# Attention heads taken between projection tiles, and expert choice spread over more tiles, in a four-layer float32 model

**Profile.** The page is one execution under the profiler, slowest core; times in us unless marked ns, Lnnn a source line. Parts: engine busy times, 40 slices in busy tenths (PEclk is TensorE's granted clock), DMA queues, the critical chain, the costliest instruction groups (busy, mean ns, idle before and its releaser), DMA issues.

```text
span 3263.9 us, 55475 instructions
## 1 busy us (share of the span) xinstructions
PE 3037.3 (93%) x19882; PEld 2727.4 (84%) x19882; DVE 2042.9 (63%) x3280; ACT 1616.6 (50%) x2892; POOL 18.8 (1%) x31
## 2 busy tenths in 40 slices
PE   7988998999899797999999999989899999999998
PEld 7977988997798666988999788877698899988886
DVE  3556554457545654698788555566459978865555
ACT  3434444446444424555777444443345567754444
POOL 0000000001000000000000000000000000000000
PEclk9989999999899867999999999997699999999999
DMA  5424554556355212444444555542144444445553
GB/s 189 156 72 134 184 179 133 182 162 65 104 187 183 91 52 90 148 156 159 143 143 140 168 189 192 188 153 88 52 150 153 154 153 139 143 154 188 191 191 124
DMA packets 129714, 475.24 MB, mean 146 GB/s; under 512 B 14495, under 2 KB 14495, under 8 KB 129200
## 3 DMA queue, kind: packets, MB, share of 16 engines
q1 hardware_dynamic: 126432, 460.38, 42.7%
q0 software_dynamic: 3152, 13.10, 2.4%
HBM read 472.30 MB, written 1.12 MB: 145 GB/s over the span
## 4 chain that ended last, share of the span: by engine, by line
PE 77%; DVE 16%; ACT 4%; issue 2%; DMA 1%; POOL 0%; DVEq 0%; ACTq 0%; SPq 0%; POOLq 0%
PE ps L1305 22%; PE ps L1306 22%; PE ps L1307 22%; DVE wl L712 5%; PE ps L1680 3%; ACT wh L315 1%; PE ps L1600 1%; PE ps L1601 1%; PE ps L1603 1%; DVE mh L1179 1%; DVE picks L1181 1%; DVE mh L1173 1%; PE ps L1602 1%; PE ps L1391 1%; DVE picks L1190 1%
## 5 line engine op out<-in xcount | busy, mean ns | idle before, releaser
L712 DVE TENSOR_TENSOR wl<-raw,wh 128x1024 fp32r<-128x1024 f32 x878 | 1075.8, 1225 | 979.0 <-ACT wh L315 974.7
L315 ACT ACTIVATE wh<-raw 128x1024 fp32r<-128x1024 f32 x878 | 930.1, 1059 | 1323.5 <-PE ps L1307 1315.1
L1305 PE MATMUL ps<-xh,wh 128*128 128x256 f32 x4496 | 1313.7, 292 | 99.5 <-DVE wl L712 39.9
L1306 PE MATMUL ps<-xl,wh 128*128 128x256 f32 x4496 | 1282.7, 285 | 0.0
L1307 PE MATMUL ps<-xh,wl 128*128 128x256 f32 x4496 | 1281.9, 285 | 0.0
L1305 PEld LDWEIGHTS ps<-xh,wh 128*128 128x128 f32 x4496 | 871.7, 194 | 132.2 <-issue 108.6
L1306 PEld LDWEIGHTS ps<-xl,wh 128*128 128x128 f32 x4496 | 873.3, 194 | 0.2
L1307 PEld LDWEIGHTS ps<-xh,wl 128*128 128x128 f32 x4496 | 871.8, 194 | 0.0
L1305 PE MATMUL ps<-wh,mh 128*128 128x512 f32 x1264 | 501.9, 397 | 14.7 <-DVE ml L724 14.7
L1306 PE MATMUL ps<-wl,mh 128*128 128x512 f32 x1264 | 497.5, 394 | 0.0
L1307 PE MATMUL ps<-wh,ml 128*128 128x512 f32 x1264 | 497.0, 393 | 0.0
(11 more groups left out here) (249 smaller groups left out, 2093.7 us busy)
## 6 DMA issues: line engine op xcount, KB each, us to landing
raw<-stream_dram SPq DMA_DIRECT2D x878, 512.0 KB, 3.3
arena<-bias_scratch POOLq DMA_DIRECT2D x16, 384.0 KB, 6.5
arena<-keys_dram POOLq DMA_DIRECT2D x2, 1024.0 KB, 5.9
arena<-ret_c_dram POOLq DMA_DIRECT2D x1, 1344.0 KB, 6.0
arena<-x_dram POOLq DMA_DIRECT2D x1, 1024.0 KB, 9.6
out_dram<-arena POOLq DMA_DIRECT2D x1, 1024.0 KB, 4.4
arena<-rg_w_dram POOLq DMA_DIRECT2D x2, 256.0 KB, 2.9
cst<-consts_dram POOLq DMA_DIRECT2D x1, 328.0 KB, 6.0
```

The source lines that it names most:

```text
L315: A(wh[b % 2][:, :, :], raw[:, b % 4, :].rearrange("p (a b) -> p a b", a=DB), ACT.Copy) \
L712: V.tensor_tensor(wl[b % 2][:, :, :], raw[:, b % 4, :].rearrange("p (a b) -> p a b", a=DB), wh[b % 2][:, :, :].bitcast(F32), ALU.subtract) ...
L1305: M(out_ap, lh, rh, start=first, stop=False, skip_group_check=skip)
L1306: M(out_ap, lh, rl, start=False, stop=False, skip_group_check=skip)
```

**Old kernel.**

| | before |
|---|---|
| time, median of three runs (lowest to highest) | 3260.24 us (3255.42 to 3260.68) |
| the profiled execution's own time | 3265.68 us |
| its span in the profile | 3263.9 us |
| mean granted TensorE clock | 0.949 |
| PE (TensorE matmul) busy | 3037.3 us, 93% |
| DVE (VectorE) busy | 2042.9 us, 63% |
| ACT (ScalarE) busy | 1616.6 us, 50% |
| the chain that ended last: PE, DVE, ACT | 77%, 16%, 4% |

**Task.**

```python
def second_block(x, ...):
    for l in range(2):
        proj = rms_norm(x, norm1_g[l]) @ w_in[l]     # q, k, v: 8 heads of 64; forget; conv; rnn; gate
        log_f = log_sigmoid(proj[..., F0:F1] + b_forget[l])
        y_att = forgetting_attention(q, k, v, log_f)
        y_conv = conformer_conv(proj[..., C0:C1], ...)   # a * sigmoid(gate), 31 taps, layer norm, silu
        y_rnn = rglru_block(proj[..., R0:R1], proj[..., G0:G1], ...)
        x = x + concatenate([y_att, y_conv, y_rnn], -1) @ w_out[l]
        x = x + peer(rms_norm(x, norm2_g[l]), ...)
    return rms_norm(x, final_g)

def forgetting_attention(q, k, v, log_f):
    cum = cumsum(log_f)
    logits = q @ k.T / sqrt(64) + cum[:, None] - cum[None, :]
    logits = where(key <= query, logits, -inf)
    return softmax(logits) @ v

def rglru_block(xr, gate_in, ...):
    xr = causal_dwconv(xr, conv_w, conv_b)           # 4 taps
    r, i = sigmoid(xr @ w_r + b_r), sigmoid(xr @ w_i + b_i)   # in blocks of 64
    log_a = -8 * r * softplus(-lam)
    return scan(exp(log_a), sqrt(-expm1(2 * log_a)) * i * xr) * gelu(gate_in)

def peer(xn, wq, k1, k2, u_tab, v_tab):
    q = xn @ wq                                      # 8 heads, 2 halves of 128
    v1, i1 = top_k(q1 @ k1, 16); v2, i2 = top_k(q2 @ k2, 16)
    sv, ci = top_k(v1[:, None] + v2[None, :], 16)    # 16 of 16,384 experts
    hid = gelu(xn @ u_tab[experts])
    return (softmax(sv) * hid) @ v_tab[experts]
```

**Modification.** The projection tiles are loaded in another order (`B_ORDER`): forget, recurrence and convolution first, then q, k and v of one pair of heads after another, the gate last. A pair's scores, softmax, turning and output stand between the tiles from the tenth on, on all three engines. The decay of a head's scores, which was two float32 products of eight rows, is one float32r product with a high and a low row; the mask is a float32r product too. The convolution's 31 taps, the recurrence and the convolution's norm are spread otherwise over the tiles, and the first two output tiles take their blocks in the order in which the mixers give them. The rates of the recurrence (`rate`) are worked out once, at the start of the kernel, for both layers. The key scores are taken after each four query tiles, two heads at a time, and a round of choosing has eight tiles, beginning with the seventh query tile.

```diff
...
+B_ORDER = [0, 5, 6, 1, 3, 2, 4] + [9 + j + 4 * m for j in range(4) for m in range(3)] + [7, 8]
...
+        rate = sb("rate", [4])
+        head_rows = sb("head_rows", [H2], F32R)
+        ident_r, tri_r, decay_r = mh[:, 0, 0:P], mh[:, 0, P:T], ml[:, 0, :]
...
+            def one_by_one(first, sources):
+                for b, g in enumerate(sources, first):
+                    sp.wait_ge(w_lo, b - 3)
+                    load(b % 4, g)
...
+            one_by_one(START["b0"], [START["b0"] + j for j in B_ORDER])
+            in_order(START["b0"] + 21, START["b1"])
+            one_by_one(START["b1"], [START["b1"] + j for j in B_ORDER])
+            in_order(START["b1"] + 21, TILES)
...
+                for p, m in enumerate(B_ORDER):
+                    hi(g0 + p + 2)
+                    dst, func, kw = dsts[m]
+                    evacuate(g0 + p, e0 + p, dst, func, **kw)
+                    j = (p - 9) // 3
+                    if p == 1:
+                        A(ident_r, ident, ACT.Copy).then_inc(mask_in, 1)
+                        A(tri_r, tri, ACT.Copy).then_inc(mask_in, 1)
+
+                        act.wait_ge(z_abs, k + 1)
+                        link(A(fz[0:H2, 2, :], fz[0:H2, 1, :], ACT.Exp, scale=-1.0))
+                        A(fz[0:H2, 3, :], fz[0:H2, 2, :], ACT.Ln, bias=ones[0:H2, 0:1]).then_inc(z_ln, 1)
+                    elif p == 5:
...
+                    elif p >= 9 and p % 3 == 0:
+                        if j:
+                            out2(2 * j - 1)
+                            heads_hi(j - 1)
+                        exps2(2 * j)
+                    elif p >= 9 and p % 3 == 1:
+                        turned2(2 * j)
+                        exps2(2 * j + 1)
+                    elif p >= 9:
+                        out2(2 * j)
+                        turned2(2 * j + 1)
+                    if p == 14:
                         act.wait_ge(rg_m2, k + 1)
                         A(mu, mu, ACT.Sqrt).then_inc(rg_mult, 1)
...
+                out2(7)
+                heads_hi(3)
+                act.wait_ge(rg_o, k + 1)
+                A(xh[:, 6:8, :], o2[:, 6:8, :], ACT.Copy).then_inc(rg_hi, 1)
+
+                act.wait_ge(cv_cen, k + 1)
+                A(csq, cy, ACT.Square).then_inc(cv_sq, 1)
+                act.wait_ge(cv_var, k + 1)
+                A(cstd[:, 0, :], ps_a[:, 3, T:2 * T], ACT.Sqrt, bias=vec[:, V_EPS2:V_EPS2 + 1],
+                  scale=1.0 / 256).then_inc(cv_std, 1)
                 act.wait_ge(cv_n, k + 1)
                 for b in range(2):
                     c = 2 * k + b
                     A(o2[:, 4 + b, :], cy[:, b, :], ACT.Silu, scale=vec[:, V_CG + c:V_CG + c + 1],
                       bias=vec[:, V_CN + c:V_CN + c + 1]).then_inc(cv_o, 1)
-
                 act.wait_ge(cv_o, 2 * k + 2)
...
+                def keys_scored(j):
+                    for c in range(NC_T):
+                        act.wait_ge(p_s, 8 * k + 2 * j + c + 1)
...
+                          ps_a[:, (2 * j + c) % 4, :].rearrange("p (a b c) -> p a b c", a=2, b=2), ACT.Copy) \
+                            .then_inc(p_sc, 1)
+
+                for q in range(16):
+                    hi(g0 + 29 + q + 2)
+                    evacuate(g0 + 29 + q, e0 + 29 + q, pq[:, q, :])
+                    if q in (4, 8, 12):
+                        keys_scored(q // 4 - 1)
+                for q in range(4):
...
+                    if q == 0:
+                        keys_scored(3)
...
+            dve.wait_ge(const_in, 32)
...
+            lam = vec[:, V_LAM:V_LAM + 4]
+            link(V.tensor_scalar(spw[:, 0, :], lam, -1.0, None, ALU.mult))
+            V.tensor_tensor(spw[:, 1, :], spw[:, 0, :], lam, ALU.max).then_inc(sp_abs, 1)
...
+            dve.wait_ge(sp_exp, 1)
+            link(V.tensor_scalar(spw[:, 3, :], spw[:, 2, :], 2.0, None, ALU.add))
...
+                link(V.tensor_scalar(spw[:, 5, :], spw[:, 5, :], 1.0 / n, None, ALU.add))
+            link(V.tensor_tensor(spw[:, 5, :], spw[:, 5, :], spw[:, 3, :], ALU.mult))
+            link(V.tensor_scalar(spw[:, 0, :], spw[:, 0, :], 0.0, -RG_C, ALU.max, ALU.mult))
...
+                lo(g0 + 11)
+                att2_max(0)
+                taps(6, 7)
+                att2_scale(0)
+                dve.wait_ge(rg_exp, 2 * (k + 1))
+                link(V.tensor_scalar(mu, th, 1.0, None, ALU.add))
...
+                att2_max(2)
+                taps(8, 9)
+                att2_scale(2)
+                heads_lo(0)
...
                 lo(g0 + 17)
-                taps(7, 9)
+                att2_max(4)
+                taps(13, 14)
+                att2_scale(4)
+                heads_lo(1)
                 lo(g0 + 18)
-                taps(9, 11)
-                values(g0 + 17, 40 + 4 * k, 4, v2)
-
-                def att2_max(h):
-                    s = h % 2
-                    softmax_max(AH + H2 * k + h, s, st2, (ps[:, s, 0:256], ps[:, s, 256:384]))
-
-                def att2_scale(h):
-                    softmax_scale(AH + H2 * k + h, h % 2, st2, (p2[:, h % 2, 0:256], p2[:, h % 2, 256:384]))
-
-                att2_max(0)
-                att2_max(1)
-                att2_scale(0)
-                for h in range(H2):
-
-                    if h < 4:
-                        taps(11 + 5 * h, 16 + 5 * h)
-                    if h == 2:
...
+                lo(g0 + 20)
+                att2_max(6)
+                taps(18, 19)
+                att2_scale(6)
+                heads_lo(2)
+                lo(g0 + 21)
+                att2_max(7)
+                value_rows(3)
+                taps(19, 20)
+                att2_scale(7)
+                lo(g0 + 22)
+                taps(20, 31)
 
                 dve.wait_ge(rg_mult, k + 1)
                 link(V.tensor_tensor(bt, bt, mu, ALU.mult))
                 for b in range(2):
                     link(V.tensor_tensor_scan(hs[:, b, :], aa[:, b, :], bt[:, b, :], 0.0, ALU.mult, ALU.add),
                          wait=(b == 1))
+                dve.wait_ge(evac, e0 + 21)
                 V.tensor_tensor(o2[:, 6:8, :], hs, gg, ALU.mult).then_inc(rg_o, 1)
-                mixed_rest(o2, DB + 6 * k + 4, 3, 4)
-                mixed_rest(o2, DB + 6 * k + 5, 4, 6)
-                mixed_rest(o2, DB + 6 * k + 6, 6, 8)
+                dve.wait_ge(cv_mean, k + 1)
+                V.scalar_tensor_tensor(out=cy, in0=ps_a[:, 3, 0:T].unsqueeze(1).to_broadcast([P, 2, T]),
+                                       scalar=-1.0 / 256, in1=cy, op0=ALU.mult, op1=ALU.add).then_inc(cv_cen, 1)
+                heads_lo(3)
+                mixed_lo(rg_hi, rg_lo, 6)
+                dve.wait_ge(cv_std, k + 1)
...
+                mixed_lo(cv_hi, cv_lo, 4)
...
-                run(g0 + 29, 16)
                 gu = g0 + 45
-                dve.wait_ge(p_sc, 8 * (k + 1))
+                at = [0]
+                for q in range(6):
+                    lo(g0 + 29 + q + 2)
+                    at[0] += 1
...
+                    def tile():
                         so_far(i)
-                        lo(gu + 7 * i + j + 2)
+                        lo(g0 + 29 + at[0] + 2)
+                        at[0] += 1
...
+                    lo(g0 + 29 + at[0] + 2)
+                    at[0] += 1
...
 
...
                         w = T if c else P
                         o = 0 if c else T
                         dst = ps[:, s, o:o + w]
                         M(dst, q2[r:r + HD, hp, c * P:(c + 1) * P], k2[r:r + HD, hp, 0:w], start=True, stop=False)
-                        M(dst, fz[0:H2, 4, c * P:(c + 1) * P], one_h.to_broadcast([H2, w]), start=False, stop=False)
-                        M(dst, one_h.to_broadcast([H2, P]), fz[0:H2, 5, 0:w], start=False, stop=False)
-                        ins = M(dst[:, w - P:w], ident, tri, start=False, stop=True)
+                        M(dst, decayed, decay_r[:, 0:w], start=False, stop=False)
+                        ins = M(dst[:, w - P:w], ident_r, tri_r, start=False, stop=True)
                     ins.then_inc(a_s, 1)
...
+                for p in range(21):
+                    tile_a(g0 + p, e0 + p, norm=4 + 2 * k if p == 0 else None)
+                    j = (p - 9) // 3
+                    if p == 5:
+                        rnn_gates()
+                    elif p >= 9 and p % 3 == 0:
+                        if j:
+                            att2_out(2 * j - 1)
+                        att2_scores(2 * j)
+                    elif p >= 9 and p % 3 == 1:
+                        att2_scores(2 * j + 1)
+                        value_turn(j)
+                        att2_turn(2 * j)
+                    elif p >= 9:
+                        att2_out(2 * j)
+                        att2_turn(2 * j + 1)
+                att2_out(7)
...
+                def tile_mixed(b, e, blocks=range(DB), first=0, last=DB - 1):
...
+                    for c in blocks:
+                        if c < 4:
+                            pe.wait_ge(a_lo, DB + 4 * k + c + 1)
```

(192 more changed lines are left out.)

211 lines of the change are left out of this document (80 added, 131 removed).

**Effect.** Faster: a run takes 3.4% less time than it did.

The changed kernel takes 3149.07 us (median of four runs, 3148.04 to 3154.48), against 3260.46 us before (3255.42 to 3263.6). The ratio is 0.966, with a 95% interval of 0.9648 to 0.9671: 111 us less.

A forecast was written before the change was run, and what follows sets the result against it. TensorE was taken to bound most of the kernel, but not the mixers' heads or the choosing; 66 us saved there and 40 here, less perhaps 2 for the rate, led to 3155 us, with 3115 to 3200 8 times in 10.

The forecast's parts named there:

- 33 us saved a layer, 66 in all: Mixers, from the norm to the third output tile: 119 us against about 152 before, in each layer.
- about 152: Old mixers' stretch in each layer, from the norm to the third output tile, in us.
- 119 forecast: New mixers' stretch per layer: 28 us for nine tiles, 65 for twelve with heads, 26 for the tail.
- The 65: Mixers: 65 us a layer claimed for the twelve projection tiles with heads between them.
- Each of the decay products cost 2.0 us a head: Old heads' stretch at clock 0.50: the same 2.0 us was claimed for query times key.
- Interleaved at full clock a head should cost about 3 us: TensorE in the mixers: query times key 1.0, decay and mask 0.5, turning and output 1.5; 25 us a layer.
- a way to slower: Mixers: half clock and waits on each head's round trip, ending near 3290 us; slower was given 0.03.
- The tail of 26 us: Mixers' end, to the third output tile: 11 taps of two blocks (10.6 us), recurrence and convolution's norm do not hide.
- About 20 us saved a layer: Choosing: eight tiles come out of the otherwise idle query stretch, 40 us saved in all.
- The forecast's 24.7: Choosing: a round over eight tiles takes about 24.7 us, still VectorE's, against 23.5 over seven.
- The 2 us for the rates moved to the start: Start of the kernel: working out the recurrence's rate there may cost 2 us.

**Why the time fell by 111 us, and where the sum was off.**

The main cause is the mixers: by the distance between the norms' variance products their stretches fell from 196.5 and 195.1 us to 149.3 and 146.9, so 95.4 of the 115.9 us by which the profiled span fell (88 against a second profile of the same old mixers). The kernel with the old choosing and only the mixers changed took 3176.1 us, against 3256.6 before. Two things make that gain, in about equal parts: each of them alone shortens the mixers' stretches by 55.1 and 48.8 us, which is 8.5 more than both together.

1. *The products for decay and mask are shorter, and among the tiles they do not bring TensorE's clock down.* With only these products changed and the heads left behind the projection tiles, the kernel took 3208.3 us, 48.3 less; there the clock stood at 0.50 for the first 20 us without weight tiles, so in these the gain is that of fewer and shorter products, until VectorE's taps set the pace. With the heads between the tiles and the old products, the changed kernel lost 47.1 us of its gain, at 3196.2. Of this 21.6 us are the clock: float32 products of the same columns but 128 rows took 3174.5 us there, with 1.00 granted where the eight-row products had got 0.66 to 1.00. The other 25.5 us are what those longer products cost at full clock against the new ones. In the old place, the float32 products of 128 rows were worth 43.2 us by themselves (3216.6 us), with 0.66 to 1.00 granted.
2. *The heads run beside the weight tiles.* Before, no tile moved for over 60 us a layer. Afterwards TensorE made 140 products in 20 us at full clock there instead of 53 at half, and waited 0.4 us for the softmax in 56.5 us. The taps, the recurrence and the first output tiles were moved with the heads; what each of these gives was not measured.

The choosing gave the rest: 10.1 and 11.4 us by the trace; as the only change it took the kernel to 3235.8 us, 20.9 less.

Step by step, the forecast of 3155 us came within 6 us of 3149.07, but by two errors that offset each other, some 29 us too few for the mixers and 18 too many for the choosing; that it came so close is luck:

- *"33 us saved a layer, 66 in all" for the mixers was too small; 47.2 and 48.2 were measured.* What was mis-sized was the old stretch, "about 152" to the third output tile, for which the forecast shows no row; its rows of that stretch are windows of 20 us. The trace has 166.3 from the first projection tile, 1089.5 to 1255.75 (counted from the norm, this stretch and the new one are some 5 us longer). The last head's output was copied only at 1242.2, and the first output tile started at 1247.76, at half clock. The new stretch came out right, 119 forecast and 117.5 measured (1090.9 to 1208.4), but with luck in its parts: the nine tiles ahead of the heads took 32.2 us, not 28, and the twelve with heads 59.4, not 65. The 65 was not the sum of its own figures either: twelve tiles of 2.9 us and 25 us of heads are 59.8. The first product of the projection tiles and the first of the third output tile, before and then after:

```profile
1089.49 0.55 PE L1305 MATMUL ps<-xh,wh 128*128 128x256 f32 x1 [4.75 <-DVE xl L781]
...
1255.75 0.28 PE L1305 MATMUL ps<-xh,wh 128*128 128x256 f32 x1
...
1090.90 0.55 PE L1401 MATMUL ps<-xh,wh 128*128 128x256 f32 x1 [4.76 <-DVE xl L827]
...
1208.40 0.58 PE L1401 MATMUL ps<-mh,wh 128*128 128x256 f32 x1 [1.12 <-DVE wl L758]
```

- *"Each of the decay products cost 2.0 us a head" before was right for one of the two*: for seven heads the records are 14.0 and 11.8 us, so 2.0 and 1.7, and the mask, whose old cost the forecast left out, was 11.1.
- *"Interleaved at full clock a head should cost about 3 us" held, for a reason that the forecast did not have.* The twelve tiles took 59.4 us, 25 more than at 2.86 us a tile, so 3.1 us a head. The forecast counted on full clock among the weight tiles, and that hung on the new products as well. With the old eight-row products between the very same tiles the clock fell to 0.83 and 0.66 in places. The forecast named a way to slower: half clock throughout, and waits on each head's round trip through VectorE and ScalarE. Of this the clock came in a mild form with the old products, without a gap in TensorE's records there, and neither came with the new ones: 1.00 granted, and 0.4 us of waiting.
- *The tail of 26 us was right.* The taps took 10.04 us (10.6 forecast), and from the last turned head to the third output tile are 1182.5 to 1208.4, 25.9 us.
- *"About 20 us saved a layer" for the choosing was twice too large.* A round with eight tiles takes 25.71 us, not 24.7, against 23.71 with seven. Each round's added tile so costs 2.0 us where in the query stretch it had cost 2.86, and eight rounds save 6.9 us, not 20. Even by the forecast's own figures, eight times 2.86 less eight times 1.2, it would have been 13.3. Why the round is longer stands in VectorE's timeline of the changed kernel:

```profile
1344.07 0.42 DVE L1277 COPY picks<-arena 128x512 f32<-128x512 f32 x1
1345.30 1.23 DVE L758 TENSOR_TENSOR wl<-raw,wh 128x1024 fp32r<-128x1024 f32 x1 [0.81 <-ACT wh L335]
...
1369.78 0.42 DVE L1277 COPY picks<-arena 128x512 f32<-128x512 f32 x1
1371.01 1.23 DVE L758 TENSOR_TENSOR wl<-raw,wh 128x1024 fp32r<-128x1024 f32 x1 [0.81 <-ACT wh L335]
```

  From copy to copy is a round, 25.71 us. The eighth subtraction ends a round and the first of the next comes after a copy of 0.42 us: there VectorE, which sets the pace, waits 0.81 us for ScalarE's rounding. The forecast's 24.7 had the added subtraction in it (1.2 us), but not this wait; the choosing itself kept its length, 15.1 us a round. The remaining 3.2 and 4.5 us a layer between 6.9 and the measured 10.1 and 11.4 were not traced to a cause. The first rounds are not like the others, 26.65 us before and 27.33 and 26.30 after in the first layer, and no run takes them apart.
- *The 2 us for the rates moved to the start* can't be told apart: the last variance product ahead of the first layer's mixers starts between 1082.8 and 1086.6 us in the four kernels that have the move, and between 1083.4 and 1084.3 in the four that have not.

**What to carry to other kernels.**

Before work is moved off a stretch at half clock, look at which products run there: float32 decay products of 128 rows in place of eight, as many and of as many columns, were worth 43 us here without any move. Count a stretch from the rows of its first and last instruction: the forecast's count of the old one was 14 of 166 us short. Look at a second execution before a stretch is priced to a few us: the same mixers took 391.6 and 384.4 us in two profiles. Where one engine takes turns between two lists, an added turn costs what its neighbours leave: two subtractions with only a 0.42 us copy between them made the pacing engine wait 0.81 us a round.

**What the runs showed of the hardware.**

TensorE was granted 0.50 from 1170 to 1230 us before, and from 1180 on its records leave no gap, while float32 products of eight rows were a good part of its work (25.8 us of records from 1172 to 1240); the same count and columns with 128 rows, most of them zero, brought 0.66 to 1.00 in the same place and 1.00 between the weight tiles. Fewer rows than 128 and more than eight were not tried. With half as many decay products, in float32r and of 128 rows, the clock in the old place was 0.50 again from 1170 to 1190 us, with records in 17.6 of the 20 us, so rows are not all that counts; why was not found.

What the two levels cost shows in the chain of waits of the changed kernel (start, duration), at the first output tiles, where TensorE had stood 7.7 us before and the granted clock was 0.57 from 1190 to 1200 us and 0.77 from 1200 to 1210:

```profile
1195.46 0.21 PE ps L1401
1195.67 0.21 PE ps L1402
...
1205.16 0.12 PE ps L1402
1205.29 0.12 PE ps L1403
```

A product of 256 columns follows the one before it after 0.21 us at the low level and after 0.12 us at the high one. The Trainium skill (TensorE: Matmul & The Clock Gate, Part 1: The HAM clock gate) names 1.2 and 2.4 GHz for the two. By these 256 columns are 0.213 and 0.107 us, an estimate; the rows agree at the low level and lie a little above it at the high one.
